# Attention values and softmax denominators from one 128-wide stationary block per head

## The edit

V, the value tile, gets 192 columns per pair: 64 of the first head, 64 of ones, 64 of the second head. Columns 0 to 127 are the stationary block of the first head (values above, ones below), columns 64 to 191 that of the second (ones above, values below). A head's product then writes values and denominators to the two halves of one bank: the first head to bank 2, the second to bank 3. All pieces of the first head of a unit come before those of the second. The ones are written once, ahead of the first down projection. ScalarE takes two logarithms of 64 partitions per pair where it took one of 128, and VectorE two multiplications of 64 partitions where it did one; TensorE waits for them head by head. The scratch of the pooling (`ptmp`) now lies in the buffer of the exponentials, which frees the room for the wider V.

```diff
-        V = sb("V", [128, 8, 512], BF16)
+        V = sb("V", [128, 8, NPAIR, 192], BF16)
-        ptmp = sb("ptmp", [128, 2, 16 + T], F32)
+        ptmp = expS[:].rearrange("p a b t -> p (a b t)")[:, 0:2 * (16 + T)].rearrange("p (a t) -> p a t", a=2)
...
-                    e.activation(out=V[:, (i % 2) * 4 + ts, :], in_=value_bank(ts), func=AF.Copy).then_inc(a_v, 1)
+                    e.activation(out=V[:, (i % 2) * 4 + ts].rearrange("p q (a v) -> p q a v", v=64)[:, :, 0:3:2, :],
+                                 in_=value_bank(ts).rearrange("p (q a v) -> p q a v", q=NPAIR, a=2),
+                                 func=AF.Copy).then_inc(a_v, 1)
...
                     if p >= 2:
-                        e.wait_ge(v_att, P - 1)
+                        e.wait_ge(v_att, 2 * (P - 1))
...
-                    e.activation(out=rr[:, p % 2, :], in_=bank[3], func=AF.Ln).then_inc(a_lnd, 1)
-                    e.wait_ge(a_lnd, P + 1)
+                    e.activation(out=rr[0:64, p % 2, :], in_=bank[2][64:128], func=AF.Ln).then_inc(a_lnd, 1)
+                    e.activation(out=rr[64:128, p % 2, :], in_=bank[3][0:64], func=AF.Ln).then_inc(a_lnd, 1)
+                    e.wait_ge(a_lnd, 2 * P + 2)
                     e.activation(out=rr[:, p % 2, :], in_=rr[:, p % 2, :], func=AF.Exp, scale=-1.0).then_inc(a_rec, 1)
...
-                    e.tensor_tensor(out=apT[:, p, :], in0=bank[2], in1=rr[:, p % 2, :],
-                                    op=ALU.mult).then_inc(v_att, 1)
+                    for hh in range(2):
+                        half = slice(hh * 64, hh * 64 + 64)
+                        e.tensor_tensor(out=apT[half, p, :], in0=bank[2 + hh][half], in1=rr[half, p % 2, :],
+                                        op=ALU.mult).then_inc(v_att, 1)
...
+            e.memset(V[:, :, :, 64:128], 1.0).then_inc(v_set, 1)
...
-                    elif first:
-                        e.wait_ge(v_att, NPAIR * c + p)
...
-                    for m_, (kb, d0, nd, at) in enumerate(placed):
-                        sl = (4 * c + kb) % 8
-                        to = slice((kb + d0) * 128, (kb + d0 + nd) * 128)
-                        begin, end = first and m_ == 0, last and m_ == len(placed) - 1
-                        for hh in range(2):
-                            h = 2 * p + hh
-                            ins = e.matmul(pv[hh * 64:hh * 64 + 64, to], lhsT=V[:, sl, h * 64:h * 64 + 64],
-                                           rhs=PT[:, U % NPT, hh, at * 128:(at + nd) * 128], start=begin, stop=end,
-                                           skip_group_check=True)
-                        for hh in range(2):
-                            ins = e.matmul(den[hh * 64:hh * 64 + 64, to], lhsT=ones[:, 0:64],
-                                           rhs=PT[:, U % NPT, hh, at * 128:(at + nd) * 128], start=begin, stop=end,
-                                           skip_group_check=True)
+                    for hh in range(2):
+
+                        if first and k > 0:
+                            e.wait_ge(v_att, 2 * (NPAIR * c + p) - 1 + hh)
+                        for m_, (kb, d0, nd, at) in enumerate(placed):
+                            sl = (4 * c + kb) % 8
+                            to = slice((kb + d0) * 128, (kb + d0 + nd) * 128)
+                            ins = e.matmul(bank[2 + hh][:, to], lhsT=V[:, sl, p, hh * 64:hh * 64 + 128],
+                                           rhs=PT[:, U % NPT, hh, at * 128:(at + nd) * 128], start=first and m_ == 0,
+                                           stop=last and m_ == len(placed) - 1, skip_group_check=True)
                     ins.then_inc(p_pv, 1)
```

More of the change, by code:

```diff
@@ L447, in rinv_qk @@
                     elif i > 0:
-                        e.wait_ge(v_att, NPAIR * i)
+                        e.wait_ge(v_att, 2 * NPAIR * i)
                     e.activation(out=rr[:, fq % 2, :], in_=bank[fq % 2], func=AF.Ln, scale=1.0 / 64,
@@ L945, in values @@
                     first, last = k % per == 0, k % per == per - 1
-                    pv, den = bank[2], bank[3]
                     if k == 0:
                         e.wait_ge(a_pool, 4 * c + 4)
-                    elif first:
-                        e.wait_ge(v_att, NPAIR * c + p)
+                        if c == 0:
+                            e.wait_ge(v_set, 4)
                     e.wait_ge(a_exp, U + 1)
@@ L1116, in mix @@
                 loaded(e, u)
-                e.wait_ge(v_att, NPAIR * i + NPAIR)
+                e.wait_ge(v_att, 2 * (NPAIR * i + NPAIR))
                 for n in range(4):
```

## What the kernel has to compute

```python
def chunked_attention(q, k, v, q_gain, k_gain, rel_bias):
    # 8 heads of 64; a chunk of 64 frames sees itself and the 8 chunks before it
    ...
        s = jnp.einsum('bqhd,bkhd->bhqk', qb, kb).astype(jnp.float32) * scale + bias
        s = jnp.where(valid[None, None], s, NEG_INF)
        p = jax.nn.softmax(s, axis=-1)
        return jnp.einsum('bhqk,bkhd->bqhd', p.astype(vb.dtype), vb)

x = x + 0.5 * swiglu_ffn(rmsnorm(x, ffn1_norm), ...)
x = x + hybrid_mixer(rmsnorm(x, mix_norm), ...)   # attention (512 columns) and pooling (512 columns)
x = x + 0.5 * swiglu_ffn(rmsnorm(x, ffn2_norm), ...)
x = rmsnorm(x, final_norm)
```

## Baseline

| what | value |
|---|---|
| time, median of 3 runs (lowest to highest) | 2375.1 us (2373.9 to 2380.32) |
| the profiled execution: its time, its span | 2354.32 us, 2352.8 us |
| busy: TensorE, VectorE, ScalarE | 98%, 40%, 34% |
| share of TensorE in the chain that ended last | 94% |
| granted TensorE clock of the cores | 0.997 to 0.998 |
| value products (L962): count, busy | 664, 83 us |
| denominator products (L966): count, busy | 664, 81 us |
| score products (L937): count | 664 |
| load of a 128x128 block of weights, mean of one | 98 ns |
| load of a 128x64 block (L962, L966), median of one | 110 ns |
| TensorE waits for the multiplication that ends a pair (L785) | 0.9 us, twice |

### Its profile

How to read it: one execution, slowest core, us unless ns; L and a number is a source line. 1 busy time by engine, 2 the same in 40 slices (tenths; PEclk the granted TensorE clock), 3 DMA queues, 4 the chain that set the end, 5 groups by cost and what they waited for, 6 DMA issues and landing times.

```text
span 2352.8 us, 35706 instructions; the slowest of 8 cores (2348.3 to 2352.8 us)
## 1 busy us (share of the span) xinstructions
PE 2315.4 (98%) x12361; PEld 1088.3 (46%) x12361; DVE 937.2 (40%) x1474; ACT 801.2 (34%) x1241; POOL 331.2 (14%) x631
## 2 busy tenths in 40 slices
PE   6999999999999999999999999999999999999998
PEld 2444544444445444544444444454444544445443
DVE  4533462452344423444234542345423453234513
ACT  2323452521245212542125421354213552216411
POOL 1111111111111111111111111111111111111110
PEclk9999999999999999999999999999999999999999
DMA  9999889799996999969999699986999879998596
GB/s 185 178 171 163 157 129 151 116 189 172 163 149 108 193 171 161 146 108 196 172 151 152 112 197 173 157 142 108 198 172 164 139 116 183 158 152 134 81 171 154
DMA packets 97372, 364.35 MB, mean 155 GB/s; under 512 B 11184, under 2 KB 11440, under 8 KB 96176
## 3 DMA queue, kind: packets, MB, share of 16 engines
q0 software_dynamic: 90288, 327.39, 87.6%
q1 hardware_dynamic: 6192, 32.81, 4.1%
q10 hardware_dynamic: 720, 1.86, 0.2%
HBM read 672.59 MB, written 16.78 MB: 293 GB/s over the span
## 4 chain that ended last, share of the span: by engine, by line
PE 94%; DMA 3%; DVE 1%; issue 1%; ACT 1%; DVEq 0%; ACTq 0%; POOLq 0%
PE ps L985 26%; PE ps L899 25%; PE ps L904 25%; PE ps L1024 4%; DMA wr<-w 3%; PE ps L1088 2%; PE ps L1138 2%; PE ps L1035 2%; PE ps L962 2%; PE ps L937 2%; PE ps L966 1%; PE ps L1120 1%; PE ps L1110 1%; PE ps L1012 1%; DMA xres<-x 0%
## 5 line engine op out<-in xcount | busy, mean ns | idle before, releaser
L899 PE MATMUL ps<-hT,wr 128*128 128x512 bf16 x2816 | 666.9, 380 | 19.0 <-DVE hT L826 15.1
L904 PE MATMUL ps<-hT,wr 128*128 128x512 bf16 x2816 | 666.2, 379 | 0.0
L985 PE MATMUL ps<-hid,wr 128*128 128x512 bf16 x2816 | 625.3, 379 | 0.0
L371 POOL DMA_DIRECT2D wr<-w x623 | 328.8, 528 | 1976.0 <-PE ps L904 1027.6
L679 DVE TENSOR_TENSOR hid<-sg,ps 128x512 bf16<-128x512 f32 x330 | 226.7, 687 | 765.3 <-PE ps L904 722.1
L432 ACT ACTIVATE sg<-ps 128x512 f32<-128x512 f32 x330 | 195.3, 596 | 808.0 <-PE ps L899 805.5
L899 PEld LDWEIGHTS ps<-hT,wr 128*128 128x128 bf16 x2816 | 275.6, 98 | 352.5 <-issue 22.4
L904 PEld LDWEIGHTS ps<-hT,wr 128*128 128x128 bf16 x2816 | 275.8, 98 | 333.1 <-issue 1.8
L985 PEld LDWEIGHTS ps<-hid,wr 128*128 128x128 bf16 x2816 | 268.6, 98 | 325.6 <-issue 11.5
L398 ACT ACTIVATE sqr<-xres 128x512 f32<-128x512 f32 x223 | 139.1, 627 | 338.7 <-DVE xres L690 307.4
L690 DVE SCALAR_TENSOR_TENSOR xres<-ps,xres 128x512 f32<-128x512 f32 x128 | 87.7, 686 | 231.5 <-PE ps L985 231.1
(11 more groups left out here) (75 smaller groups left out, 1123.1 us busy)
## 6 DMA issues: line engine op xcount, KB each, us to landing
wr<-w POOLq DMA_DIRECT2D x623, 512.0 KB, 7.7
y<-xres SPq DMA_DIRECT2D x30, 512.0 KB, 12.4
xres<-x SPq DMA_DIRECT2D x7, 2048.0 KB, 15.6
xres<-x SPq DMA_DIRECT2D x2, 512.0 KB, 8.3
xres<-x ACTq DMA_DIRECT2D x2, 512.0 KB, 11.4
etab<-biasT SPq DMA_DIRECT2D x1, 1024.0 KB, 14.5
wr<-w POOLq DMA_DIRECT2D x2, 256.0 KB, 10.3
y<-xres ACTq DMA_DIRECT2D x1, 512.0 KB, 2.8
```

The lines of the kernel that those rows point to most:

```text
L371: e.dma_start(out=wr[:, u % NW, :], in_=w_h[source(u)]).then_inc(s_w[u % NW], 16)
L899: ins = e.matmul(bank[b], lhsT=w[:, c, :], rhs=h[:, c, :], start=(c == 0), stop=(c == NDC - 1))
L904: ins = e.matmul(bank[b + 1], lhsT=w[:, NDC + c, :], rhs=h[:, c, :], start=(c == 0), stop=(c == NDC - 1))
L985: ins = e.matmul(bank[6 + d % 2], lhsT=blocks(unit_at["dn", i, f, t // 16])[:, t % 16, :], rhs=hid[:, fc, :], start=(fc == 0), stop=(fc == ...
```

## A guess before measuring

TensorE, 98% busy, was taken to bound the kernel. From 2375.1 us, 7.6 us of closed holes came off and 4 us of waits were added: about 2371 us, range 2363 to 2380.

## Measured

New time over old: 1.0040, so close to no change.

The change made the kernel slower by 0.4%: 2384.6 us (median of 7, lowest 2382.5) against 2375.1 us, ratio 1.0040 with a 95% interval of 1.0025 to 1.0055. The two profiled executions can't be subtracted from each other: that of before ran at a granted clock of 0.998 and 20 us under its timed runs, that of the change at 0.987.

What follows compares the result with a forecast made beforehand.

Steps and rivals of the forecast that it cites:

- The hole after the 64-wide products closes: Between a step's attention values and the down projection: full-width products leave no 0.10 us hole; 76 steps, 7.6 us gained.
- The count of streamed columns decides, not that of instructions: On TensorE in the 76 weaving steps: half the instructions go, but streamed columns, and so their time, stay the same.
- The strongest way to the other side: TensorE's 240 short products: non-overlapping loads lose 44 ns each, 10.6 us; about 2382 us with waits; held unlikely (slower: 0.16).
- The waits at the turns of pairs: TensorE at single-unit steps, two of a tile's three turns: 16 or so waits of 0.2 to 0.4 us, 3 to 6 us.
- credit: At a pair's end: 0.2 us taken off the added chain because the second head is needed later, leaving 0.9 us.
- The second logarithm: On ScalarE at a pair's end: adds about 0.5 us to the chain.
- The second multiplication: On VectorE at a pair's end: adds 0.6 us to the chain.
- the new chain fit: In a step with two units, the pair's end lengthened by 0.9 us was claimed to fit.

## Review

### Why the prediction was wrong

The main cause of the measured outcome: splitting a pair's logarithm and multiplication into halves of 64 partitions lengthened the chain that frees the two banks by more than TensorE had to spare, and TensorE waited for it 41 times, 14.4 us of idle time, at the turns of pairs (where the next pair may first write the banks). The full-width products with the old end of a pair, in a kernel that leaves out the true denominators and the second head's values, ran 9.4 us under the kernel before; with the new end they ran 8.8 us over it, so the new end cost 18.2 us. Each of the two differences is known to some 4 us. The forecast was 2375.1 - 7.6 + 4, about 2371 us, in a range up to 2380; the time was 2384.6 us, so the gain was about right and the cost more than four times the forecast.

*The hole after the 64-wide products closes: right.* The forecast was 76 steps of 0.10 us, 7.6 us. Full-width products followed by the down projection leave no hole, a step's values take 0.88 us instead of 1.00, and with the old end of a pair kept the kernel was 9.4 us faster. "TensorEngine Tiling (Array Packing)" of the Trainium skill, under Key Properties, says that changing the tiling mode drains TensorE. The trace agrees for the change from 64-wide to full blocks: 0.10 us of hole before, about 0.02 after.

*The count of streamed columns decides, not that of instructions: right.* With 664 products in place of 1328, a step of 3072 columns took 1.32 us, 0.43 ns per column; the full-size products of the down projection take 0.42.

*The strongest way to the other side, loads of 128x128 blocks (98 ns) that short products (54 ns) can't cover: didn't happen.* 14 products, six of them of 128 columns, kept 0.43 ns per column, and the kernel with them alone was faster.

*The waits at the turns of pairs: the step that failed.* The forecast named them, and sized them at 16 waits of 0.2 to 0.4 us, 3 to 6 us. There were 41, worth 18.2 us: 17 for the first head, about the number forecast, and 24 for the second head, which it had put down as a credit. The term was mis-sized in four places, to be read where the step before a turn has a single unit. In the kernel before the multiplication ended 0.71 us before the next pair's values began (464.45 and 465.16); after, the second one ends at 470.05, 0.87 us behind the time at which the values would have begun (0.54 us after the scores of 468.64, 469.18). The timelines behind this, first TensorE, ScalarE and VectorE of the changed kernel:

```profile
464.64 0.61 PE L968 MATMUL ps<-PT,V 128*128 128x384 bf16 x4
465.09 3.62 PE L987 MATMUL ps<-hid,wr 128*128 128x512 bf16 x16
468.64 0.61 PE L943 MATMUL ps<-qn,kT 64*128 64x256 bf16 x8
469.47 0.38 PE L968 MATMUL ps<-PT,V 128*128 128x128 bf16 x3 [0.22 <-DVE apT L790]
470.20 1.26 PE L968 MATMUL ps<-PT,V 128*128 128x128 bf16 x11 [0.34 <-DVE apT L790]
```

```profile
465.57 1.02 ACT L517 ACTIVATE expS<-ps 128x1024 f32<-128x1024 f32 x1
466.61 0.59 ACT L532 ACTIVATE rr<-ps 64x512 f32<-64x512 f32 x1
467.23 0.59 ACT L533 ACTIVATE rr<-ps 64x512 f32<-64x512 f32 x1
467.91 0.63 ACT L535 ACTIVATE rr<-rr 128x512 f32<-128x512 f32 x1
```

```profile
468.64 1.41 DVE L790 TENSOR_TENSOR apT<-ps,rr 64x512 bf16<-64x512 f32 x2 [0.66 <-ACT rr L535]
```

and the same turn in the kernel before:

```profile
461.43 1.02 ACT L515 ACTIVATE expS<-ps 128x1024 f32<-128x1024 f32 x1
462.33 0.60 ACT L530 ACTIVATE rr<-ps 128x512 f32<-128x512 f32 x1
463.02 0.63 ACT L532 ACTIVATE rr<-rr 128x512 f32<-128x512 f32 x1
```

```profile
463.76 0.69 DVE L785 TENSOR_TENSOR apT<-ps,rr 128x512 bf16<-128x512 f32 x1
```

- The second logarithm was put at 0.5 us. It costs 0.62 (466.61 to 467.23), and the first starts 1.04 us after the exponential before it instead of 0.90 (465.57 to 466.61; 461.43 to 462.33), 0.14 us more.
- The second multiplication was put at 0.6 us; the pair takes 1.41, 0.72 more than 0.69.
- The hole that closed brings TensorE to the next turn 0.12 us sooner. This gain was added to the sum and not taken off the slack. With the two lines above it makes 1.60 us, and 0.71 + 0.87 is 1.58. The forecast had 1.1.
- Products resume about 0.15 us after the end of the multiplication that they wait for (second head: 470.05 to 470.20). The slack was counted to the start of the products, without this time.

So both heads wait at the two single-unit turns of a tile (0.29 and 0.52 us late), and the second head also at the two-unit turn, where the forecast had the new chain fit: 0.37 us late (454.91 and not 454.54). Five waits in each of six tiles are 30 of the 41; the other 11 are in the first and last tile and are longer, up to 1.1 us: they hold 6.3 of the 14.4 us of idle time, and the forecast had nothing for them beyond its 0.2 to 0.4 us each. The forecast gave the second head 0.2 us of credit for being needed later; where the first head is late too, the credit is gone. Finally, a wait costs more than its idle time, 0.07 us more for a first head (0.29 late, 0.22 idle) and 0.17 for a second (0.52 and 0.35), so 14.4 us of idle time stand for some 20 us (14.4 + 17 x 0.07 + 24 x 0.17, an estimate; 18.2 were measured).

Which of the two halves weighs more is not sharp: with a single logarithm, which leaves out the true denominators, the changed kernel was 14.0 us faster, with a single multiplication, which leaves out the second head's values, 12.0.

### What to carry to other kernels

Here 64 partitions took as long as 128, on ScalarE (594 and 602 ns for a logarithm) and on VectorE (689 and 692 ns for a multiplication): before a result is split over two halves of the partitions or two banks, count each instruction that is split twice, and set the longer chain against the slack of every kind of turn, not of one. The slack is measured to where the waiting engine would arrive after the change, with the change's own gain taken off, and with the time from signal to start. When a step is good and its tail bad, try the step alone: here a layout that leaves both heads' denominators to one logarithm and both values to one multiplication would be worth up to 9.4 us.

### What the runs showed of the hardware

- Neighbouring instructions that use different partitions did not overlap. Two multiplications of 64 partitions took 1.41 us, 0.72 from start to start, while VectorE operations of 128 partitions in a row started 0.60 apart (449.07, 449.67, at 0.68 us each), and what followed the multiplication of 128 partitions started 0.61 us after it (463.76, 464.37). Two half logarithms started 0.62 us apart at 0.59 us each. A logarithm of partitions 64 to 127 written to 0 to 63 started 1.04 us after a 1.02 us exponential, one that stays on its partitions 0.90 us after. That the change of partitions is the cause is argued from these pairs, not isolated.
- A product that waited for the multiplication started 0.36 us after its end where TensorE's wait for it stood ahead of other waits (the two waits of the kernel before, 2174.02 to 2174.38), and 0.14 us after where it stood last (the changed kernel). The width of the products differs between the two as well, so the cause is open.
- In the first profile of the changed kernel the clock fell to 0.81, neither of the two levels of 1.2 and 2.4 GHz, nine times on core 7, seven of them some 293 us apart behind a tile's attention, in stretches of some 15 us on cores 4 to 7, with shorter ones of about 5 us on cores 0 to 3, from full busy time at 1.00. Nine stretches of 15 us at 0.81 cost some 25 us (9 x 15 x 0.19, an estimate), and the span of this profile is 21.5 us over that of the later one (2384.5 and 2363.0). Windows of TensorE and the other engines there (granted clock third from the end of a line):

```profile
480.00:490.00 10.00, 10.00 (x48) 4.55 (x47) 6.73 (x12) 4.13 (x7) 1.58 (x3) 1.00 0.91 147
490.00:500.00 10.00, 10.00 (x42) 4.22 (x40) 9.58 (x16) 6.19 (x10) 1.06 (x2) 0.86 0.99 172
500.00:510.00 10.00, 10.00 (x41) 4.24 (x40) 4.88 (x8) 1.19 (x2) 1.58 (x3) 0.85 1.02 234
510.00:520.00 10.00, 10.00 (x48) 4.53 (x47) 3.90 (x6) 1.79 (x3) 1.58 (x3) 1.00 1.00 168
```

  The same kernel showed none of it later, with the same ratio to the kernel before. "TensorE: Matmul & The Clock Gate" of the Trainium skill, in Part 1, knows a limiter that takes a whole die to 13/16 (0.81) of the clock when three of its cores run dense products. The level agrees with this trace. The time at it doesn't: all eight cores ran dense products at 98% busy, and the stretches were short, and absent in the later profile (0.996 to 0.998). That the limiter was at work here, and what sets when it acts, no run here shows.
